# A decoder layer on eight cores: token block 3 of the value sums as one fp32 product, and a ring of seven pairs

**Profiler page.** The page is one execution under the profiler, slowest core; times in us unless marked ns, Lnnn a source line. Parts: engine busy times, 40 slices in busy tenths (PEclk is TensorE's granted clock), DMA queues, the critical chain, the costliest instruction groups (busy, mean ns, idle before and its releaser), DMA issues.

```text
span 646.8 us, 9763 instructions; the slowest of 8 cores (643.1 to 646.8 us)
## 1 busy us (share of the span) xinstructions
PE 587.0 (91%) x4080; PEld 345.4 (53%) x4080; DVE 172.5 (27%) x329; ACT 153.0 (24%) x327; POOL 18.5 (3%) x23
## 2 busy tenths in 40 slices
PE   5589999999999998999999899999999899976674
PEld 2125666666666663454566566666666548721111
DVE  2211333331322337221691413000133430021002
ACT  1111443242442421221211311111344422100010
POOL 1000300000000000000000000000000000000000
PEclk9989999999999998999999999999999999999998
DMA  8999999999999999999999999999999999999994
GB/s 264 338 340 345 339 324 298 313 340 338 336 322 329 335 313 341 276 295 336 339 343 337 340 317 341 338 339 335 335 309 342 343 344 344 320 333 340 342 342 145
DMA packets 29565, 210.12 MB, mean 325 GB/s; under 512 B 3409, under 2 KB 3537, under 8 KB 4305
## 3 DMA queue, kind: packets, MB, share of 16 engines
q1 hardware_dynamic: 29522, 209.50, 97.3%
HBM read 208.96 MB, written 0.52 MB: 324 GB/s over the span
## 4 chain that ended last, share of the span: by engine, by line
PE 73%; DMA 20%; DVE 4%; ACT 1%; issue 1%; SPq 0%; DVEq 0%; ACTq 0%
PE ps L954 30%; DMA raw<-stream 20%; PE ps L1098 7%; PE ps L974 6%; PE ps L1077 5%; PE ps L1032 4%; PE ps L1078 4%; PE ps L1079 4%; PE ps L1034 3%; PE ps L1033 3%; PE ps L988 2%; PE ps L1002 1%; PE ps L1140 1%; PE ps L1149 1%; PE ps L1107 1%
## 5 line engine op out<-in xcount | busy, mean ns | idle before, releaser
L954 PE MATMUL ps<-raw,own 128*64 128x512 f32 x832 | 202.4, 614 | 16.3 <-DMA raw<-stream 14.0
L954 PEld LDWEIGHTS ps<-raw,own 128*64 128x64 f32 x832 | 54.4, 139 | 109.0 <-issue 83.5
L814 ACT ACTIVATE ut<-ps,nw 128x512 f32<-128x512 f32 (+1 forms) x48 | 29.5, 615 | 158.3 <-PE ps L1079 158.3
L1386 DVE SCALAR_TENSOR_TENSOR tr<-ps,nw,tr 128x512 fp32r<-128x512 f32 (+1 forms) x48 | 31.8, 662 | 128.0 <-ACT tr L796 128.0
L1032 PE MATMUL ps<-tile,tr 128*128 128x256 f32 (+3 forms) x160 | 57.9, 362 | 0.0
L974 PEld LDWEIGHTS ps<-raw,q 128*64 128x64 f32 x768 | 43.4, 137 | 22.6 <-issue 22.2
L1077 PE MATMUL ps<-pt_hi,xh 128*128 128x256 f32 (+3 forms) x160 | 53.3, 333 | 0.6 <-DVE mark L1480 0.6
L974 PE MATMUL ps<-raw,q 128*64 128x128 f32 x768 | 51.4, 275 | 1.9 <-DVE tr L1386 1.0
L1098 PE MATMUL ps<-raw,ut 128*64 128x128 f32 x768 | 52.3, 279 | 0.0
L785 ACT ACTIVATE kz<-ps 128x512 f32<-128x512 f32 (+1 forms) x48 | 25.3, 527 | 109.2 <-PE ps L974 109.0
L1078 PE MATMUL ps<-pt_lo,xh 128*128 128x256 f32 (+3 forms) x160 | 50.5, 316 | 0.0
(11 more groups left out here) (177 smaller groups left out, 485.8 us busy)
## 6 DMA issues: line engine op xcount, KB each, us to landing
raw<-stream SPq DMA_DIRECT2D x197, 1024.0 KB, 11.5
raw<-stream SPq DMA_DIRECT2D x2, 512.0 KB, 15.9
ik_raw<-ikw SPq DMA_DIRECT2D x1, 640.0 KB, 22.6
x_again<-own_rows SPq DMA_DIRECT2D x1, 512.0 KB, 3.8
out<-o_rows SPq DMA_DIRECT2D x2, 256.0 KB, 2.0
cst<-consts SPq DMA_DIRECT2D x1, 130.0 KB, 3.9
nw<-norms SPq DMA_DIRECT2D x1, 20.0 KB, 3.7
post_row<-post_w SPq DMA_DIRECT2D x1, 8.0 KB
```

The source lines that it names most:

```text
L814: nc.scalar.activation(dst, src, ACT.Copy, scale=nw[:, col:col + 1]).then_inc(u_ready, 1)
L954: ins = mm(ps[T * par:T * par + T, GROUP_BANKS[p], :], rows[:, k, :], w[:, GC * par:GC * par + GC], start=k == 0, stop=k == units_of(name) ...
L1386: V.scalar_tensor_tensor(out=lo, in0=ps[:, keys_bank(n), 0:columns(m)], scalar=nw[:, col:col + 1], in1=hi.bitcast(F32), op0=ALU.mult, op1= ...
```

**Timings so far.**

| | us |
|---|---|
| time, median of 3 runs | 655.71 (653.08 to 656.28) |
| the profiled execution's own time | 648.6 |
| its span, first to last instruction, slowest core | 646.8 (cores 643.1 to 646.8) |
| PE busy | 587.0 (91%) |
| weight loads of PE | 345.4 (53%) |
| DVE, ACT, POOL busy | 172.5, 153.0, 18.5 |
| PE waiting for the stream in projection matmuls | 35.4 |

**Task.**

```python
D_MODEL, SEQ, MEM_TOKENS = 2048, 512, 256      # fp32 throughout, one layer
h = rms_norm(x, pre_norm_w)
z = h @ w_in                                   # 2048 columns in, about 19,500 out, split among the branches
# A: retention, 8 heads of 128:   o = decayed (q k^T) v, per-head norm, silu gate
# B: sparse attention, 8 heads:   index scores -> top 128 keys -> softmax with ALiBi -> values, silu gate
# C: attention into 256 memory tokens, 4 heads of 256, silu gate
merged = sum over branches of sigmoid(g_b) * (y_b @ w_up_b)
out = x + rms_norm(merged @ w_o, post_norm_w)
```

**Patch.** For retention and sparse attention, the value step's product for token block 3 uses the tokens and the attention weights whole, in one fp32 matmul, where three fp32r ones stood. The last quarter of each x unit is thus copied into `xh` unrounded (by GpSimd), and has no remainder. The array `xl` shrinks from 32 KB to 24 KB a partition, and the ring gets those 8 KB as a seventh pair. The memory tokens' remainders get a view of their own on the same room. VectorE and GpSimd share the remainders of x at column 576 of 768. The estimated cost of a value step is 2.0 where it was 2.15, a few small items are placed one or two units later, the second bank for groups may be used from value step 0 on, and the schedule, with more pairs and other costs, deals the units anew.

```diff
-PAIRS = 6
+PAIRS = 7
...
-COST = {..., "U": 2.15, ...}
+COST = {..., "U": 2.0, ...}
...
-CUT = 800
+CUT = {"x": 576, "m": 800}
+ROUNDED = {"x": 3 * UNIT // 4, "m": UNIT}
...
-    waiting = deque([("ik", 7), None, ("PT", R, 0), ("PT", R, 1), ("PT", R, 2)] +
+    waiting = deque([("ik", 7), None, None, ("PT", R, 0), ("PT", R, 1), ("PT", R, 2)] +
...
         if s == 0:
             emit("scores out")
-        elif s == 2:
             second = len(units)
...
-                        after(5 + 2 * r, "PT", A, r)
+                        after(6 + 2 * r, "PT", A, r)
...
-            after(2, "spread", 0)
+            after(4, "spread", 0)
...
-        xl, at_xl = place("xl", [P, 8, UNIT], F32R)
+        at_xl = room(3 * 8192)
+        xl, _ = place("xl", [P, 8, 3 * UNIT // 4], F32R, at=at_xl)
+        xh_whole, _ = place("xh_whole", [P, 8, UNIT], at=at_xh)
+        ml, _ = place("ml", [P, 4, UNIT], F32R, at=at_xl)
...
+                pt_whole[m], _ = place(f"pt_whole{m}", [P, P], at=at + 4 * PT_AT[BLOCKS - 1])
...
# gpsimd
-                nc.gpsimd.tensor_tensor(lo[:, CUT:], src[:, CUT:], hi[:, CUT:].bitcast(F32),
-                                        ALU.subtract).then_inc(lo_pool, 1)
+                ins = nc.gpsimd.tensor_tensor(lo[:, cut:end], src[:, cut:end], hi[:, cut:end].bitcast(F32), ALU.subtract)
+                if end < UNIT:
+                    ins = nc.gpsimd.tensor_copy(xh_whole[:, UNITS[u][1], end:], src[:, end:])
+                ins.then_inc(lo_pool, 1)
...
# scalar
-                nc.scalar.activation(hi, src, ACT.Copy).then_inc(hi_ready, 1)
+                end = ROUNDED[what]
+                nc.scalar.activation(hi[:, 0:end], src[:, 0:end], ACT.Copy).then_inc(hi_ready, 1)
...
+                if m != M and r == 1:
+                    n -= P
+                    nc.scalar.activation(pt_whole[m][:, :], ps[:, MISC, n:GC], ACT.Copy)
...
# tensor, value_sums
                 for k, (at, lo, hi, col) in enumerate(parts):
-                    x_hi, x_lo = xh[:, i, at:at + P], xl[:, i, at:at + P]
-                    last = k == len(parts) - 1
+                    if m != M and k == BLOCKS - 1:
+                        ins = mm(dst[:, col:], xh_whole[:, i, at:at + P], pt_whole[m][:, :],
+                                 start=False, stop=True, skip_group_check=True)
+                        continue
+                    x_hi, x_lo = xh[:, i, at:at + P], (ml if m == M else xl)[:, i, at:at + P]
+                    last = m == M and k == 1
                     mm(dst[:, col:], x_hi, pt_hi[m][:, lo:hi], start=k == 0, stop=False, skip_group_check=True)
                     mm(dst[:, col:], x_hi, pt_lo[m][:, lo:hi], start=False, stop=False, skip_group_check=True)
                     ins = mm(dst[:, col:], x_lo, pt_hi[m][:, lo:hi], start=False, stop=last, skip_group_check=True)
...
# vector
-                V.tensor_tensor(lo[:, 0:CUT], src[:, 0:CUT], hi[:, 0:CUT].bitcast(F32),
+                V.tensor_tensor(lo[:, 0:cut], src[:, 0:cut], hi[:, 0:cut].bitcast(F32),
...
-                n = min(GC, pt_hi[m].shape[1] - GC * r)
+                n = min(GC, pt_hi[m].shape[1] - GC * r) - (P if m != M and r == 1 else 0)
```

More of the change, by code:

```diff
@@ L75 @@
 PT_ROUNDS = ((0,), (1, 3), (2,))
-PAIRS = 6
+PAIRS = 7
 WOVEN = 3
 LAG, TILES = 3, 5
-COST = {"T": 0.53, "S": 1.2, "S2": 0.9, "U": 2.15, "turn": 0.55, "PT": 0.55, "xt": 0.55, "mt": 0.55, "spread": 0.5, "ik": 1.0,
+COST = {"T": 0.53, "S": 1.2, "S2": 0.9, "U": 2.0, "turn": 0.55, "PT": 0.55, "xt": 0.55, "mt": 0.55, "spread": 0.5, "ik": 1.0,
         "idx": 0.55, "spare": 0.4, "score": 1.1, "iw": 1.0, "iw2": 0.3, "key": 0.97, "val": 0.93}
@@ L514, in build @@
         at_idx = room(12288)
-        pt_hi, pt_lo = {}, {}
+        pt_hi, pt_lo, pt_whole = {}, {}, {}
         for m, at, n in ((R, at_ptr, SPAN), (A, at_pta, SPAN), (M, at_ptm, GC)):
@@ L518, in build @@
             pt_lo[m], _ = place(f"pt_lo{m}", [P, n], F32R, at=at + 4 * n)
+            if m != M:
+                pt_whole[m], _ = place(f"pt_whole{m}", [P, P], at=at + 4 * PT_AT[BLOCKS - 1])
         pw, _ = place("pw", [P, SPAN])
@@ L558, in build @@
         ik_w, _ = place("ik_w", [P, KT, IDX_DIM], at=at_xl + 16384)
-        junk, _ = place("junk", [P, 2, GC], at=at_xl + 24576)
+        junk, _ = place("junk", [P, 2, GC], at=at_xl + 20480)
         iq_s, _ = place("iq_s", [P, 8, 2, T], F32R, at=at_idx)
@@ L610, in split_parts @@
         def split_parts(u):
-            i = UNITS[u][1]
-            return raw_place(u), xh[:, i, :], xl[:, i, :]
+            what, i = UNITS[u]
+            return raw_place(u), xh[:, i, :], (xl if what == "x" else ml)[:, i, :]
         def turned_tile(it):
@@ L716, in _ @@
                 src, hi, lo = split_parts(u)
+                cut, end = CUT[UNITS[u][0]], ROUNDED[UNITS[u][0]]
                 pool.wait_ge(hi_ready, SPLIT[u] + 1)
-                nc.gpsimd.tensor_tensor(lo[:, CUT:], src[:, CUT:], hi[:, CUT:].bitcast(F32),
-                                        ALU.subtract).then_inc(lo_pool, 1)
+                ins = nc.gpsimd.tensor_tensor(lo[:, cut:end], src[:, cut:end], hi[:, cut:end].bitcast(F32), ALU.subtract)
+                if end < UNIT:
+                    ins = nc.gpsimd.tensor_copy(xh_whole[:, UNITS[u][1], end:], src[:, end:])
+                ins.then_inc(lo_pool, 1)
                 if UNITS[u] == ("x", 1):
@@ L738, in split @@
                 elif what == "m":
-                    act.wait_ge(u_full, 16 + 2 * (i + 1))
-                nc.scalar.activation(hi, src, ACT.Copy).then_inc(hi_ready, 1)
+                    act.wait_ge(u_full, 16 + 4 * (i + 1))
+                end = ROUNDED[what]
+                nc.scalar.activation(hi[:, 0:end], src[:, 0:end], ACT.Copy).then_inc(hi_ready, 1)
                 for c in range(4):
@@ L1266, in split @@
                 src, hi, lo = split_parts(u)
+                cut = CUT[UNITS[u][0]]
                 dve.wait_ge(hi_ready, SPLIT[u] + 1)
-                V.tensor_tensor(lo[:, 0:CUT], src[:, 0:CUT], hi[:, 0:CUT].bitcast(F32),
+                V.tensor_tensor(lo[:, 0:cut], src[:, 0:cut], hi[:, 0:cut].bitcast(F32),
                                 ALU.subtract).then_inc(lo_dve, 1)
```

**After the run.** The edit saved 1.3% of the run time.

The changed kernel took 646.54 us in the median (645.68 to 646.72) beside 656.0 us for the kernel before on the same chip. The ratio is 0.9868, with a 95% interval from 0.9834 to 0.9902: faster by 1.3%, about 8.7 us.

A forecast was written before the change was run, and what follows sets the result against it. PE was taken as the limit with the stream right behind; up to 5 us from PE and up to 3 us from depth, overlapping and partly lost in new waits, were taken as 5 us off: 650.5 us, range 644 to 657.

The forecast's parts named there:

- the term for the product: Block 3 of 32 value steps: one fp32 product for three matmuls saves about 0.16 us a step, 5 us of PE.
- PE is the limit and the stream is right behind it.: Value steps: PE full from 404 to 420 us, DMA at 338 GB/s; from 598 to 614 us the other way round.
- The seventh pair: Ring: 1 MB or 3.1 us more stream, up to 3 us from depth, nothing where PE is full throughout.
- The second dip, at 259 us: Transfers at 276 GB/s from 259 to 275 us; this and 97 to 113 us lose 5 us, depth recovering part.
- The strongest way to the other side: Ahead of the value steps: shorter steps hide less selection and softmax, PE stands longer, tail late, about 660 us; slower 0.17.

The follow-up runs named there:

- the one with the new dealing: Changed kernel with a ring of six pairs and three fp32r products for block 3, new dealing and moved items kept: 644.91 us beside 649.39, ratio 0.9925.

**Why the prediction was right in its direction and short in its size.**

Forecast were 650.5 us (5 us less) in a range of 644 to 657; measured were 646.5 us, a ratio of 0.9868. The direction and the range held. The sum did not: two of its terms were mis-sized, and the largest was missing.

That the time lay in the range was in part luck: the term for the product was some 3 us too large, and the largest term, 5 to 6 us, was not in the sum.

The main cause is the place of a few small items in the order of PE's work, not the product that gave the change its name. It is the largest part, about half of the gain; the seventh pair comes next and the product last. With the items moved and the changed splits of x kept, but a ring of six pairs and three products for block 3, the kernel stood at 0.9905 of the kernel before, while the whole change, on the same chip, stood at 0.9841: 0.95 of 1.59 per cent, or 6.2 of 10.3 us. From the other end, the changed kernel with the items and the dealing (the order in which the schedule hands out the units) put back stood at 0.9912, 0.7% above the 0.9841 of the whole (two sets of runs). Before, PE waited 3.2 us ahead of the transposes of the retention weights for VectorE, which gave a PSUM bank back only at the end of its chain for the index keys. The queue that fills the ring waited 9.3 us for a pair around this, against at most 5.9 us there in the changed kernel, and the rate of the transfers from 259 to 275 us, the mean of eight cores, was 285 GB/s; it was 341 with the whole change. Seven pairs with the old order did not lift it (279).

One of the moves put into the kernel before by itself, a single empty place ahead of those transposes, gave 0.9949, 3.3 us. The 3.2 us of waiting became 0.5, but other waits for VectorE grew by 2.1 us, and the dip moved ahead, to 293 and 303 GB/s from 227 to 259 us; so where the whole 3.3 us come from is not shown. The other three moves put into the kernel before by themselves, which took 4.0 us out of later waits, gave 1.0007, nothing.

Step by step:

- "PE is the limit and the stream is right behind it." Held. The stretches from 404 to 420 us, with PE full, and from 598 to 614 us, with the stream full, look as before, and where the traces show a gain it is in stretches in which the transfers had lost rate.
- The fp32 product saves 0.16 us a step, 5 us in all. Mis-sized: 0.05 us a step, 1.6 us in all. The distance from block 3's first matmul to the next unit's first one was 0.37 us before and is 0.32 us. The forecast took the end of the last record (0.44 us) on one side and the recorded length of one transpose (0.27 us) on the other. Records overlap, and their ends are modelled; what can be subtracted are starts. And a transpose was no stand-in for the product: by its starts it takes 0.09 us (four in 0.35 us), which would have put the saving still higher, at 0.28 us a step. Two runs that differ only in the product, both with seven pairs and the old dealing, stood at 0.9912 and 0.9944 of before, 2.1 us apart. With three products put back and the rest of the change kept the kernel stood at 0.9891; from the 0.9868 of the whole change 5 us would have made it 0.994, from its 0.9841 in the later runs 0.992, the edge of the interval. So the small size rests on the starts, and the times agree with it. One fp32 product hardly beats three fp32r ones at this width. The Trainium skill, in "FP8 and Floating Point Precision" under "TensorE Precision Notes", lists true FP32 as four passes through the array. By that, at a third of the 0.37 us for each pass, the product would take 0.49 us (an estimate). The trace does not show passes, only two records per product, and the measured 0.32 us is less.
- The seventh pair gives up to 3 us, but nothing where PE is full throughout. The size was about right: a ring of seven pairs with the old dealing and three products gave 0.9944, about 3.6 us, with the changed splits of x in it. The condition was wrong. From 97 to 113 us PE was busy for the whole stretch, 16.00 of 16 us, and still the rate there followed the number of pairs in every kernel: 299 to 317 GB/s with six, 331 to 339 with seven (means of eight cores). A PE that is always busy can still free pairs unevenly: around there the queue waited up to 8.4 us at a stretch for PE before and 8.3 us after, and with six pairs single slices of 1 us fell to 139 GB/s.
- The second dip, at 259 us, was counted as the ring's to take back. Wrong: it belongs to the items. Seven pairs and the fp32 product with the items at their old places kept it, at 292 GB/s.
- The strongest way to the other side was that shorter steps leave VectorE's chains less to hide behind, with 660 us. The prediction looked at the right place, the joint ahead of the value steps, and had the sign wrong: the items' move took the wait there away. The diff showed the extra empty place, and PE's waits in the trace of before had the 3.2 us. In the sum the moved items and the new dealing were put at nothing; they stood only as a risk.

What stays open: the empty place by itself gives 0.51%, the other moves by themselves nothing, but all of them with six pairs and three products 0.95%. That last kernel also kept the changed splits of x on the other engines, which weren't tried by themselves. Whether the rest comes from those splits or from the moves acting together is not shown. The ratios hint at the moves: among kernels that all have the splits, the seventh pair and the product on top of the new dealing gave 0.85% (0.9841 against 0.9925), and the product 0.32% (0.9912 against 0.9944), which leaves 0.53% for the pair, about as much as pair and splits together gave beside the kernel before (0.56%). But each of these ratios is uncertain by 0.1 to 0.3%, and the intervals of the two for the product overlap. Nor does the time follow the second dip closely: the kernel with only the items moved had 308 GB/s left from 275 to 291 us and was no slower than the one with the new dealing, which had 341.

**What to carry to other kernels.**

When PE and the stream are level, list every wait of PE that is not for the stream, even single ones of 1 to 3 us, and ask which of them leaves a dip of the transfers behind it; one empty place, which moved the items behind it by one, was worth 3.3 us here, twice the 1.6 us that rewriting 32 steps saved on PE, while 4.0 us of other waits were removed for nothing. Look where a dip goes when its cause is removed: here it partly moved ahead. Price a matmul by the distance between starts, not by the recorded length, and from a row of the same kind: a transpose of this shape took 0.09 us and the product 0.32 us. To tell what more buffers will repair, look at the rate on fine slices, and check first whether the dip has a stall of PE in front of it: the seventh pair lifted the dip without a stall and left the one behind the stall.

**What the runs showed of the hardware.**

An fp32 product of 128x128 by 128 columns took 0.32 us from its start to the next unit's, three fp32r ones of the same width 0.37 us, and one fp32 transpose of that shape 0.09 us. Three fp32r ones of 512 columns, in the same value step of before, took 0.34, 0.24 and 0.22 us from start to start, 0.80 us together, so a quarter of the columns cost nearly half of the time. A DMA share of 0.99 to 1.01 over 16 us did not mean full rate: 298 and 330 GB/s both showed it. And a kernel's level differed between sets of runs: the kernel before stood at 656.0, 651.4, 649.4 and 654.3 us in four sets of runs, while the ratio of the changed one in two of them was 0.9868 (0.9834 to 0.9902) and 0.9841 (0.9827 to 0.9856), within each other's reach. The Trainium skill gives about 358 GB/s as a core's share of its HBM, in "HBM Reference" under "Specifications (TRN2)"; the fullest stretches here, 340 to 345 GB/s as means of the eight cores, lie 4 to 5% under it.
